# A two-layer decoder trunk on eight cores: the first group's v products in another order, one scale on VectorE, two small loads later

**Profiler page.** The page is one execution under the profiler, slowest core; times in us unless marked ns, Lnnn a source line. Parts: engine busy times, 40 slices in busy tenths (PEclk is TensorE's granted clock), DMA queues, the critical chain, the costliest instruction groups (busy, mean ns, idle before and its releaser), DMA issues.

```text
span 454.3 us, 7814 instructions; the slowest of 8 cores (450.2 to 454.3 us)
## 1 busy us (share of the span) xinstructions
PE 428.9 (94%) x2372; PEld 197.9 (44%) x2372; DVE 303.5 (67%) x649; ACT 177.5 (39%) x298; POOL 145.5 (32%) x241
## 2 busy tenths in 40 slices
PE   2879999999999999999999999999999999999990
PEld 1334445444444444444444444444444444444440
DVE  1654847577984677867587767667566655867665
ACT  3424243374124814249143751137313642324063
POOL 8346010710035553651047272181005210470000
PEclk9989999999999999999999999999999999999997
DMA  7999999980609824630538004010130004310013
GB/s 198 174 170 186 214 256 196 173 151 6 95 6 164 152 42 103 214 114 1 73 123 270 1 7 94 1 30 3 23 72 2 1 1 93 140 69 5 1 73 113
DMA packets 35833, 43.28 MB, mean 95 GB/s; under 512 B 27256, under 2 KB 27888, under 8 KB 34224
## 3 DMA queue, kind: packets, MB, share of 16 engines
q0 software_dynamic: 4288, 20.45, 23.7%
q1 hardware_dynamic: 5296, 14.88, 10.4%
q10 hardware_dynamic: 26208, 7.45, 8.9%
HBM read 42.19 MB, written 10.09 MB: 115 GB/s over the span
## 4 chain that ended last, share of the span: by engine, by line
PE 88%; ACT 4%; DVE 3%; DMA 2%; issue 2%; POOL 1%; ACTq 0%; DVEq 0%; POOLq 0%
PE pF L543 60%; PE pF L1086 22%; DMA xg<-x 2%; PE pF L1056 2%; PE pF L1018 2%; ACT vscr L833 1%; PE pT L573 1%; DVE xg L1095 1%; PE pF L573 1%; ACT hT L881 1%; PE pT L510 1%; ACT vscr L433 1%; PE pF L1047 1%; DVE vn_sb L644 0%; DVE hT L514 0%
## 5 line engine op out<-in xcount | busy, mean ns | idle before, releaser
L543 PE MATMUL pF<-hT,win 128*128 128x512 bf16 x1024 | 232.6, 381 | 2.5 <-DVE vn_sb L644 2.5
L543 PEld LDWEIGHTS pF<-hT,win 128*128 128x128 bf16 x1024 | 99.1, 98 | 119.2 <-issue 6.3
L1086 PE MATMUL pF<-wout,mix 128*128 128x512 bf16 (+1 forms) x520 | 113.4, 376 | 0.2 <-DVE mix L1038 0.2
L1086 PEld LDWEIGHTS pF<-wout,mix 128*128 128x128 bf16 x520 | 50.0, 98 | 58.7 <-issue 1.7
L1095 DVE TENSOR_TENSOR xg<-pF,xg 128x512 f32<-128x512 f32 (+1 forms) x65 | 44.3, 682 | 30.3 <-PE pF L1086 28.1
L543 PE MATMUL pF<-win,hT 128*128 128x512 bf16 x256 | 57.5, 382 | 1.0 <-DVE hT L514 1.0
L488 ACT ACTIVATE vscr<-xg 128x1024 bf16<-128x1024 f32 x40 | 42.3, 1058 | 32.4 <-DVE xg L1095 24.7
L500 ACT ACTIVATE hb<-xg,ssx 128x1024 bf16<-128x1024 f32 x28 | 30.7, 1143 | 59.4 <-PE pF L1086 55.6
L451 POOL TENSOR_SCALAR ssx<-ssx 128x1 f32<-128x1 f32 (+3 forms) x24 | 9.7, 403 | 130.5 <-ACT vscr L488 122.5
L629 ACT ACTIVATE vscr<-pF 128x512 f32<-128x512 f32 x32 | 19.1, 598 | 75.4 <-PE pF L543 62.3
L451 POOL TENSOR_SCALAR ss<-ss 128x4 f32<-128x4 f32 (+1 forms) x34 | 10.4, 307 | 102.8 <-DVE ss L632 102.3
(11 more groups left out here) (113 smaller groups left out, 341.8 us busy)
## 6 DMA issues: line engine op xcount, KB each, us to landing
win<-win_h POOLq DMA_DIRECT2D x8, 1024.0 KB, 41.6
y<-xg SPq DMA_DIRECT2D x12, 512.0 KB, 3.1
xg<-x SPq DMA_DIRECT2D x9, 512.0 KB, 5.6
wout<-wout_h POOLq DMA_DIRECT2D x4, 1024.0 KB, 32.8
xg<-x POOLq DMA_DIRECT2D x7, 512.0 KB, 45.5
win<-win_h POOLq DMA_DIRECT2D x4, 256.0 KB, 12.9
win<-win_h POOLq DMA_DIRECT2D x2, 512.0 KB, 19.5
y<-hT SPq DMA_DIRECT2D x4, 256.0 KB, 2.1
```

Source lines behind the costliest of these rows:

```text
L543: r = h.matmul(out=out_ap, lhsT=lhsT(k), rhs=rhs(k), start=(k == 0), stop=(k == 7))
L1086: r = h.matmul(out=pf[:, 0:w], lhsT=mix[:, k, i * 128:(i + 1) * 128], rhs=wout[l][:, hf, k, c0:c0 + w], start=(k == 0), stop=(k == 7))
```

**Old kernel.**

| what | value |
|---|---|
| time, median of 3 runs | 455.52 (455.37 to 456.79) |
| profiled execution: its time, its span (core 3) | 455.9, 454.3 |
| spans of cores 0 to 7 | 451.8, 452.8, 450.7, 454.3, 450.2, 454.1, 452.0, 450.3 |
| granted TensorE clock, cores 0 to 7 | 0.993, 0.986, 0.993, 0.989, 0.990, 0.989, 0.990, 0.993 |
| TensorE matmuls busy | 428.9 (94%) |
| VectorE, ScalarE, GpSimd busy | 303.5, 177.5, 145.5 |

**Computes.**

```python
h = rmsnorm(x, norm_g)
proj = jnp.einsum('btd,de->bte', h, w_in)
a_in, a_gate, u, v, b_gate = ...            # five blocks of 512 columns
# group A: trailing means over 2/4/8/16 positions minus the token
a_out = pool_mix(ctx, ..., w_pool, pool_scale) * jax.nn.silu(a_gate)
# group B: chunks of 128 positions, four heads of 128
vn = rmsnorm(v.reshape(B, T, 4, 128), v_norm_g)
b_out = chunk_mix(u, vn, w_s, b_s) * jax.nn.silu(b_gate)   # u * (tril(w_s) @ vn + b_s)
y = x + jnp.einsum('bte,ed->btd', jnp.concatenate([a_out, b_out], axis=-1), w_out)
```

**Patch.** The v products of the first item are issued in another order: pieces 0 and 1 of tiles 0 and 1, then the fourth tile's transposes, then tile 2, piece 2 of tiles 0 to 2, and tile 3; the last piece follows for each tile as before. One idle matmul is left out there, and four are added between v and a_in. The third tile is scaled by VectorE instead of ScalarE. In the queue of loads, w_pool changes places with b_gate's weights, and the mask with w_s of layer 0 changes places with u's weights.

```diff
         load_win(0, C_AIN)
         load_win(0, C_AGATE)
+        load_win(0, C_BGATE)
         load_wpool(0)
-        load_win(0, C_BGATE)
+        load_win(0, C_U)
         stage(stg[:, 0:640], wsk_d[:, 0:640], [buf("mask"), buf("wsf0")], eng=POOL)
-        load_win(0, C_U)
         load_wout(0, (0,))
@@ norm_first
-            if i < 2:
+            if i < 3:
                 S.emit(DVE, lambda h: h.tensor_scalar(out=hb[:, i % NHB, :], in0=xa, scalar1=rsx[:, c:c + 1], ...
@@ run_item
+            banks = [None] * TPG
+            last = HALVES
             if n == 0:
+                def v_part(tiles, *pieces):
+                    for j in pieces:
+                        for i in tiles:
+                            banks[i] = proj_tm(l, i, C_V, banks[i], ((2 * j, 2 * j + 2),))
+
                 idle_mm(5, norm_first(0))
                 norm_first(1)
                 norm_tr(0, 0, 0)
@@
                 norm_first(3)
                 idle_mm(4)
                 norm_tr(0, 0, 2)
-                banks = [proj_tm(l, i, C_V, parts=((0, 2),)) for i in range(2)]
-                idle_mm(1)
-                norm_tr(0, 0, TPG - 1)
-                banks += [proj_tm(l, i, C_V, parts=((0, 2),)) for i in range(2, TPG)]
+                v_part((0, 1), 0, 1)
+                norm_tr(0, 0, 3)
+                v_part((2,), 0, 1)
+                v_part((0, 1, 2), 2)
+                v_part((3,), 0, 1, 2)
                 at("pre")
-
-            last = HALVES
-            if n > 0:
-                banks = [None] * TPG
-            else:
-                for k0 in (2, 4):
-                    for i in range(TPG):
-                        proj_tm(l, i, C_V, banks[i], ((k0, k0 + 2),))
                 last = ((6, 8),)
@@ between the v products and a_in
             if n == 0:
+                idle_mm(4)
                 banks = [proj_fm(l, C_AIN + g * 128, parts=((0, 4),)) for g in range(4)]
                 last = ((4, 8),)
```

**After the run.** Run time stayed within half a per cent, down by 0.26%.

The changed kernel took 454.46 us (median), against 455.62 us for the kernel before. The ratio is 0.9974, with a 95% interval of 0.9962 to 0.9985. So it is faster by about 1.2 us, where 2.8 us were forecast. The time lies inside the forecast range of 450.8 to 455.0 us, but the gain of 0.26% is under 0.3%, and for a time within 0.3% of before the forecast had given a chance of 0.22, against 0.72 for a larger gain. (Some executions in which one die ran at a lower granted clock are left out of the ratio.)

A forecast was written before the change was run, and what follows sets the result against it. TensorE, nearly gapless from 31.98 us, was taken as the bound: 2.0 us from v plus 1.5 us of clock made 3.5, less 0.2 to 0.7 us of a_gate wait, about -2.8 us: 452.8 us, range 450.8 to 455.0.

The forecast's parts named there:

- The v products come 2 us earlier: First item: about 12 of 26 v matmuls run in the wait ahead, so v ends near 24.5 instead of 26.5 us.
- The clock no longer falls there, and it makes 3.5 us in all on core 3: Behind the a_in waits: core 3's clock fall (0.66 over 5 us, about 1.5 us) goes, added to 2.0 us.
- Only 0.2 to 0.7 us comes back as a wait for a_gate: First a_gate product would move from 37.7 to 34.2 us, its block lands at 34.4; 0.2 to 0.7 us is lost.
- cores without a fall of the clock still gain about 1 us: Cores without the clock's fall stand nearer to the a_gate limit and gain about 1 us; the slowest core sets the time.
- The clock behind that wait: Slower case: a_gate wait or held transposes idle TensorE until one core's clock falls for longer; 457.2 us, slower 0.06.
- a_gate, w_pool and the masks: Loads the forecast followed: a_gate is the limit; w_pool and masks, later by up to 2 us, still come before use.
- The load order and the move to VectorE count for nothing: VectorE's scaling delays the second hT by 0.9 us, counted as nothing; w_pool and masks still come before use.

**Why the forecast had the direction right and the size wrong.**

**The cause of the outcome.** The change does let TensorE do the first item's work about 3.6 us sooner, but two thirds of it (2.4 us of 3.6) is given back because the weights, which come one block behind the other in a queue without pauses (the DMA engines' busy share was about 1 from 30 to 40 us), do not come earlier. With a_gate's block loaded only behind the eighth tile of rows, and the first item's a_gate products reading a_in's weights instead (the same work for TensorE), the changed kernel took 451.9 us, 3.6 us less than before; with the block in its place, 454.5 us, 1.2 us less. The same exchange gave the kernel before nothing (455.4 us, ratio 1.0001). Of what is given back, the wait for a_gate's block is enough by itself: with u's block taken out of the queue instead, so that only what comes behind a_gate and b_gate is early, the time stayed at 454.6 us.

**The v products come 2 us earlier: right, with a loose sum.** They end at 24.6 us on core 3, where 24.5 had been forecast and 26.5 measured before. Twelve products at 0.213 us, which the forecast moved into the wait ahead, would be 2.6 us and not 2.0. Measured from the first v product, which came 0.4 us later in this execution, the products end 2.4 us sooner. The a_in products that wait for the v banks moved from 30.36 and 31.98 to 28.02 and 29.65, by 2.3 us each.

**The clock no longer falls there, and it makes 3.5 us in all on core 3: right.** Its 1.5 us came back: the granted clock of that stretch, 30 to 35 us, is 1.00 in the changed kernel, where it had been 0.66. The first w_pool product, the first one behind a_in, a_gate and the first half of b_gate, is 3.45 us earlier. That the four idle matmuls did it is not shown: in the one execution profiled without them, the granted clock was 1.00 from 20 to 33 us on all eight cores as well.

**Only 0.2 to 0.7 us comes back as a wait for a_gate, and cores without a fall of the clock still gain about 1 us: this is the step that failed.** The forecast took the landing of a_gate on core 3, the slowest core (34.4 us), set it against the arrival of TensorE on the same core (34.2 us), and let the sum for core 3 stand for the kernel. On core 3 no wait for a_gate came at all, since the block landed at about 34.0 us in this execution. But the eight cores begin their v products at different times (13.5 to 17.2 us), and a_gate's block lands at much the same time on all of them, 25.2 to 27.4 us behind its issue. A core that begins early reaches a_gate early and finds the block missing: 2.16 us on core 0, 1.90 on core 1, 2.55 on core 5, 1.75 on core 7, 0.9 to 1.0 on cores 2 and 6. In the kernel before, TensorE waited for no weight block on any of the eight cores. The three cores that began first needed 59.2 to 60.2 us from their first v product to the second item, where 58.0 to 58.4 us had been the measure of before without a fall of the clock: they gained nothing and lost 0.8 us and more. So the end is now set by cores that gained little, whichever of them is last: the starts of the second item lie within 0.6 us of each other on five cores (73.92 to 74.54 us), where the latest two of before stood at 76.28 and 76.12 us.

**The clock behind that wait: named as the way to a slower kernel, and it happened, without making it slower.** On cores 0 and 5 the granted clock was 0.68 and 0.79 in the 5 us from 35 us on, with stretches at its lower level, 1.2 GHz. It cost 1.5 us on core 5 (the 48 products behind the wait took 11.84 us there and 10.35 us on core 7) and 1.7 us on core 0. It made no core later than the slowest of before. Nor did it set the time here: cores 1 and 3, at full clock, start their second item later (74.44 and 74.54 us) than cores 0 and 5 (73.92 and 74.02 us). The Trainium skill, "TensorE: Matmul & The Clock Gate", section "HAM oscillation — how this bites in real kernels", describes a kernel whose waits for the next slice of an operand let TensorE's clock fall, so that the work behind each wait starts at the lower clock. This trace agrees for cores 0 and 5; behind the waits of 1.90 and 1.75 us on cores 1 and 7 the clock stayed at 1.00.

**The wait for the second half of wout: missing from the sum.** It took 1.31 us of core 3's gain, and with 0.4 us of small differences behind it this is what lies between the 3.45 us gained up to the first w_pool product and the 1.74 us left at the second item. On four other cores it took 0.5 to 1.0 us. The forecast named a_gate, w_pool and the masks, and followed no load behind them. The block lies behind a_gate's in the same queue, with seven other transfers between them. Its slack could have been read from the trace of before: on core 3 it was issued at 11.65 us and landed 52.7 us later, at 64.4, and its first product, the 33rd of the output product, stood at about 67.6 us (an estimate from 60.68 us and 0.216 us each). These 3.2 us are less than the 3.45 us that the work was to move, and in the changed kernel's execution the block landed about 1 us later still. In the time of the kernel this wait is second to that for a_gate: with u's block out of the queue it was gone, and the kernel took the same time within the noise.

**The load order and the move to VectorE count for nothing: right as far as can be told.** The kernel before with nothing but the new order of loads took 455.3 us (ratio 0.9997, 0.9986 to 1.0009). With a_gate's block out of the way, the changed kernel took 451.9 us with the third tile scaled on VectorE and 452.1 us with it on ScalarE, with overlapping intervals.

**Left open.** Whether the four idle matmuls between v and a_in are worth their place: without them the kernel took 454.9 us, and the intervals overlap. How much of the 2.4 us given back is waiting and how much is clock was not separated by a run. The traces speak for the waiting: in the run with u's block out of the queue a core at full clock behind a wait of 1.82 us started its second item at 74.00 us, and one with a wait of 2.34 us and the lower clock behind it at 74.19 us. And the order of the v products was not run without the rest of the change.

The cast from float32 to bf16 keeps all weight loads on GpSimd's queue, by the Trainium skill, "DMA: Bandwidth & Descriptors", section "SWDGE vs HWDGE vs iDMA", which allows a cast during DMA only for transfers issued from GpSimd; no run here tried another queue.

**What to carry to other kernels.**

When a tuned stage is fed by a queue that never pauses, list the landing and the first use of every block still to come, on every core, before you count what an earlier start is worth. On each core the gain stops at the smallest of those slacks, and the core with the least slack need not be the slowest core of the profile: here it was the cores that began first. A fast test of this is the pair of runs used here: take one block out of the stream in both kernels; if the old one stays and the new one moves, the loads took the difference. And a short wait for data can cost more than its length: behind 2.55 us of waiting, the products of one core took 1.5 us longer at the lower clock.

**What the runs showed of the hardware that had not been expected.**

- Equal gaps do not give equal clocks. In the kernel before, TensorE stood still on all eight cores for 1.9 us and then 0.6 us in front of the third and fourth group of a_in products; the granted clock was 0.66 from 30 to 35 us on cores 1 and 3 and 1.00 on the other six. In the changed kernel with u's block loaded late, a wait of 2.34 us was followed by the lower clock on core 4 (0.66 from 35 to 40 us) and one of 2.26 us by the full clock on core 7 (1.00).
- The cores of one execution start their first v product at quite different times: 13.5 to 17.2 us in the changed kernel, with the same instructions on every core. Which core is the slowest changes from run to run.
